# A decoder layer: x tiles scaled by diagonal products on TensorE, small rows on other queues, one value product between x tiles, roots in one ScalarE step

## The diff under test

Each x tile is no longer scaled by VectorE: VectorE makes a 128x128 diagonal matrix of the tile's 128 factors, and TensorE multiplies the tile by it in eight full products, which scale and turn it at once. The x loads are split around the first weight slab, and the small parameters are loaded from the queues of ScalarE, GpSimd and SyncE in another assignment. TensorE does the first `a` product after tile 3 and the first `g` product after tile 5; `c_raw` is turned after tile 7. The first gating step stands ahead of the memory rows' norm on ScalarE. Mean, epsilon and root of every norm are one ScalarE instruction, and before the last stores the next tile's reciprocal stands ahead of the product of the current one.

```diff
     dt_raw = sb("dt_raw", 149, [NP, 2])
-    xs0 = [sb(f"xs0_{i}", at_kb, [P, D]) for i, at_kb in enumerate((150, 154, 164.5, 168.5))]
+    scale_x = sb("scale_x", 150, [P, NT, P])
 
     lift = [sb("lift0", 160.5, [P, 2, PQ, P]), sb("lift1", 32, [P, 2, PQ, P])]
...
@@ -532,45 +532,63 @@
                 pe.wait_ge(norm.scaled, t + 1)
                 turn_tile(src, banks, (key, t))
 
-            for t in range(NT):
-                turn_rows(nx, xs0[t % 4], t, (4, 5) if t % 2 else (6, 7), "x")
-
+            def turn_scaled(t):
+
+                banks = (4, 5) if t % 2 else (6, 7)
+                pe.wait_ge(nx.scaled, t + 1)
+                take(*banks)
+                for c in range(KD):
+                    b = banks[c // 4]
+                    last = nc.tensor.matmul(bank[b][:, (c % 4) * P:(c % 4 + 1) * P], h[:, t, c * P:(c + 1) * P],
+                                            scale_x[:, t, :], start=True, stop=True)
+                    if c % 4 == 3:
+                        give(b, last, ("x", t, c // 4))
+
+            def project_in(w, i, half):
+                b = 2 * w + half
+                take(b)
+                for k in range(KD):
+                    last = nc.tensor.matmul(bank[b][:], slab[w][:, k, i * P:(i + 1) * P],
+                                            xT[:, k, half * BANK:(half + 1) * BANK],
+                                            start=(k == 0), stop=(k == KD - 1))
+                give(b, last, ("agu"[w], i, half))
+
+            for t in range(2):
+                turn_scaled(t)
             pe.wait_ge(poles_in, 16 * 3)
             pe.wait_ge(consts_ready, 3)
             for i in range(3):
                 last = turn(bank[2][:, i * NP:(i + 1) * NP], a_raw[:, i, :], NP)
             give(2, last, "a_raw")
+            for t in range(2, NT // 2):
+                turn_scaled(t)
+
+            pe.wait_ge(nx.stored, NT // 2)
+            slab_loaded(pe, 0)
+            project_in(0, 0, 0)
+            turn_scaled(4)
+            turn_scaled(5)
+            slab_loaded(pe, 1)
+            project_in(1, 0, 0)
+            turn_scaled(6)
+            turn_scaled(7)
             pe.wait_ge(late_params_in, 16 * 3)
+            take(3)
             for ri in range(2):
                 for p in range(NP):
                     o = (ri * NP + p) * CH
                     last = turn(bank[3][:, o:o + CH], c_raw[:, ri, p * P:(p + 1) * P], CH)
             give(3, last, "c_raw")
-
-
-            for n in range(2):
-                slab_loaded(pe, n)
+            pe.wait_ge(nx.stored, NT)
             for i in range(KC):
                 for half in range(2):
-                    if i == 0:
-                        pe.wait_ge(nx.stored, (half + 1) * NT // 2)
-                    for w, b in ((0, half), (1, 2 + half)):
-                        take(b)
-                        for k in range(KD):
-                            last = nc.tensor.matmul(bank[b][:], slab[w][:, k, i * P:(i + 1) * P],
-                                                    xT[:, k, half * BANK:(half + 1) * BANK],
-                                                    start=(k == 0), stop=(k == KD - 1))
-                        give(b, last, ("ag"[w], i, half))
+                    if i > 0 or half > 0:
+                        for w in range(2):
+                            project_in(w, i, half)
             slab_loaded(pe, 2)
             for i in range(KC):
                 for half in range(2):
-                    b = 4 + half
-                    take(b)
-                    for k in range(KD):
-                        last = nc.tensor.matmul(bank[b][:], slab[2][:, k, i * P:(i + 1) * P],
-                                                xT[:, k, half * BANK:(half + 1) * BANK],
-                                                start=(k == 0), stop=(k == KD - 1))
-                    give(b, last, ("u", i, half))
+                    project_in(2, i, half)
             for t in range(MT):
...
 
             x_rows = x[0].rearrange("(t p) d -> t p d", p=P)
-            for t in range(NT):
+            for t in range(NT // 2):
                 sp.dma_start(h[:, t, :], x_rows[t]).then_inc(x_in[t], 16)
-            sp.dma_start(a_raw[:, 0, :], A_re[0].rearrange("(n g) p -> n (g p)", g=2)).then_inc(poles_in, 16)
-            sp.dma_start(a_raw[:, 1, :], A_im[0].rearrange("(n g) p -> n (g p)", g=2)).then_inc(poles_in, 16)
-            sp.dma_start(dt_raw[:], log_dt[0].rearrange("(n g) -> n g", g=2)).then_inc(poles_in, 16)
-            sp.wait_ge(params_in, 16 * 9)
+            for i, w in enumerate((conv_b, conv_ln_w, conv_ln_b, ssm_D.rearrange("a g c -> a (g c)"))):
+                sp.dma_start(rows_raw[32 + 4 * i:36 + 4 * i, :],
+                             w[0].rearrange("(c p) -> c p", p=P)).then_inc(params_in, 16)
+            sp.dma_start(taps_raw[0:TAPS * KC, :], conv_w[0].rearrange("k (c p) -> (k c) p", p=P))\
+              .then_inc(params_in, 16)
             load_slab(0)
+            for t in range(NT // 2, NT):
+                sp.dma_start(h[:, t, :], x_rows[t]).then_inc(x_in[t], 16)
             load_slab(1)
-            sp.dma_start(c_raw[:, 0, :].rearrange("h (g p) -> h g p", p=NS),
-                         C_re[0].rearrange("g h p -> h g p")).then_inc(late_params_in, 16)
-            sp.dma_start(c_raw[:, 1, :].rearrange("h (g p) -> h g p", p=NS),
-                         C_im[0].rearrange("g h p -> h g p")).then_inc(late_params_in, 16)
-            sp.dma_start(par[:, 48:56], norm_ffn_w[0].rearrange("(p c) -> p c", p=P)).then_inc(late_params_in, 16)
             load_slab(2)
-            sp.wait_ge(nx.scaled, 7)
+            full(sp, ("x", 6, 1))
             sp.dma_start(mem_rows[:], mem[0].rearrange("(t p) d -> p t d", p=P)).then_inc(mem_in, 16)
...
         def _(pool):
             link = linker(pool, pool_step)
+            link(nc.gpsimd.memset(eps[:], EPS))
             link(nc.gpsimd.memset(ident[:], 0.0))
             nc.gpsimd.affine_select(out=ident[:], in_=ident[:], compare_op=ALU.not_equal, fill=1.0, base=0,
                                     pattern=[[-1, P]], channel_multiplier=1).then_inc(consts_ready, 1)
             nc.gpsimd.memset(means[:], 1.0 / DC).then_inc(consts_ready, 1)
-            for w, r in ((norm_mix_w, 0), (norm_x_w, 8), (norm_mem_w, 16), (norm_ffn_w, 24)):
-                pool.dma_start(rows_raw[r:r + KD, :], w[0].rearrange("(c p) -> c p", p=P)).then_inc(params_in, 16)
-            for i, w in enumerate((conv_b, conv_ln_w, conv_ln_b, ssm_D.rearrange("a g c -> a (g c)"))):
-                pool.dma_start(rows_raw[32 + 4 * i:36 + 4 * i, :],
-                               w[0].rearrange("(c p) -> c p", p=P)).then_inc(params_in, 16)
-            pool.dma_start(taps_raw[0:TAPS * KC, :], conv_w[0].rearrange("k (c p) -> (k c) p", p=P))\
-                .then_inc(params_in, 16)
+            pool.dma_start(a_raw[:, 0, :], A_re[0].rearrange("(n g) p -> n (g p)", g=2)).then_inc(poles_in, 16)
+            pool.dma_start(a_raw[:, 1, :], A_im[0].rearrange("(n g) p -> n (g p)", g=2)).then_inc(poles_in, 16)
+            pool.dma_start(dt_raw[:], log_dt[0].rearrange("(n g) -> n g", g=2)).then_inc(poles_in, 16)
+            for ri, c in enumerate((C_re, C_im)):
+                pool.dma_start(c_raw[:, ri, :].rearrange("h (g p) -> h g p", p=NS),
+                               c[0].rearrange("g h p -> h g p")).then_inc(late_params_in, 16)
+            pool.dma_start(par[:, 48:56], norm_ffn_w[0].rearrange("(p c) -> p c", p=P)).then_inc(late_params_in, 16)
             for ri, b in enumerate((B_re, B_im)):
...
-            pool.wait_ge(nx.scaled, NT)
+            full(pool, ("x", NT - 1, 1))
             link(nc.gpsimd.memset(shifts[:], 0.0))
...
-                act.wait_ge(norm.var, t + 1)
-                nc.scalar.activation(st[:, 1, t:t + 1], st[:, 1, t:t + 1], ACT.Sqrt).then_inc(norm.root, 1)
+                act.wait_ge(norm.squares, t + 1)
+                nc.scalar.activation(st[:, 1, t:t + 1], st[:, 0, t:t + 1], ACT.Sqrt, bias=eps[:, 0:1], scale=1.0 / D)\
+                    .then_inc(norm.root, 1)
 
             def act_scale(norm, dst, src, t, st):
                 act.wait_ge(norm.rstd, t + 1)
                 nc.scalar.activation(dst, src, ACT.Copy, scale=st[:, 2, t:t + 1]).then_inc(norm.scaled, 1)
 
+            for w, r in ((norm_mix_w, 0), (norm_x_w, 8), (norm_mem_w, 16), (norm_ffn_w, 24)):
+                act.dma_start(rows_raw[r:r + KD, :], w[0].rearrange("(c p) -> c p", p=P)).then_inc(params_in, 16)
             act.wait_ge(x_in[0], 16)
             act_squares(nx, h[:, 0, :], 0, junk_x[:], stat)
+            act.wait_ge(consts_ready, 1)
             for t in range(NT):
                 if t + 1 < NT:
                     act.wait_ge(x_in[t + 1], 16)
                     act_squares(nx, h[:, t + 1, :], t + 1, junk_x[:], stat)
                 act_root(nx, t, stat)
+
+            def conv_gates(i, half):
+                n = 2 * i + half
+                if n > 0:
```

(95 more changed lines are left out.)

## The computation

```python
def rms_norm(x, w):
    x32 = x.astype(jnp.float32)
    y = x32 * lax.rsqrt(jnp.mean(x32 * x32, axis=-1, keepdims=True) + EPS)
    return (y * w.astype(jnp.float32)).astype(x.dtype)
...
        hn = rms_norm(h, norm_mix_w[l])
        proj = hn @ w_in[l]
        conv_a = proj[..., :D_CONV]
        conv_g = proj[..., D_CONV:2 * D_CONV]
        ssm_u = proj[..., 2 * D_CONV:]
        y_conv = conformer_conv(conv_a, conv_g, conv_w[l], conv_b[l], conv_ln_w[l], conv_ln_b[l])
        y_ssm = s5_mixer(ssm_u, ssm_A_re[l], ssm_A_im[l], ssm_log_dt[l], ssm_B_re[l], ssm_B_im[l],
                         ssm_C_re[l], ssm_C_im[l], ssm_D[l], ssm_glu_w[l])
        h = h + jnp.concatenate([y_conv, y_ssm], axis=-1) @ w_out[l]
        h = h + memory_cross_attention(rms_norm(h, norm_x_w[l]), rms_norm(mem, norm_mem_w[l]),
                                       xq_w[l], xk_w[l], xv_w[l], xo_w[l])
        h = h + hierarchical_moe(rms_norm(h, norm_ffn_w[l]), router_group_w[l], router_group_b[l],
                                 router_expert_w[l], router_expert_b[l],
                                 moe_w1[l], moe_w3[l], moe_w2[l])
    return rms_norm(h, final_norm_w)
```

## Where the time went without the edit

| what | us |
|---|---|
| median of 3 executions (1420.92 to 1428.37) | 1428.15 |
| the profiled execution, its own time | 1425.3 |
| its span in the profile | 1423.6 |
| TensorE busy | 1273.8 (89%) |
| VectorE busy | 735.8 (52%) |
| ScalarE busy | 477.5 (34%) |
| GpSimd busy | 398.1 (28%) |
| memory traffic, mean over the span | 204 GB/s |
| VectorE: setup arithmetic, `ct` to the last `ph` | 34.48 to 60.4 |
| VectorE: first instruction of the convolution | 72.37 |
| VectorE: `states` of the first scan written | 238.2 |

### Profiler output for the unedited kernel

The page is one execution under the profiler, slowest core; times in us unless marked ns, Lnnn a source line. Parts: engine busy times, 40 slices in busy tenths (PEclk is TensorE's granted clock), DMA queues, the critical chain, the costliest instruction groups (busy, mean ns, idle before and its releaser), DMA issues.

```text
span 1423.6 us, 14872 instructions
## 1 busy us (share of the span) xinstructions
PE 1273.8 (89%) x5499; PEld 849.3 (60%) x5499; DVE 735.8 (52%) x988; ACT 477.5 (34%) x649; POOL 398.1 (28%) x489
## 2 busy tenths in 40 slices
PE   4999998999699998999996499999999999999990
PEld 4444447777488765888885356666545656455540
DVE  5699999738433233244535746555215553045513
ACT  3200021334422343334332035544224443144413
POOL 6087869999000000000000002322112222122210
PEclk8999997999899999999997599999999999999995
DMA  9000410332330130001016777999999999899936
GB/s 308 37 1 0 148 59 1 104 104 89 113 143 1 66 128 0 30 30 60 30 48 257 282 276 278 386 393 391 400 355 373 398 394 402 319 355 401 385 134 254
DMA packets 68234, 282.37 MB, mean 198 GB/s; under 512 B 12320, under 2 KB 20592, under 8 KB 43584
## 3 DMA queue, kind: packets, MB, share of 16 engines
q1 hardware_dynamic: 56256, 259.82, 46.9%
q0 software_dynamic: 8384, 17.21, 5.0%
q10 hardware_dynamic: 3520, 4.36, 0.8%
HBM read 260.91 MB, written 29.88 MB: 204 GB/s over the span
## 4 chain that ended last, share of the span: by engine, by line
PE 74%; DVE 13%; ACT 5%; issue 3%; DMA 3%; SPq 1%; POOL 0%; ACTq 0%; POOLq 0%; DVEq 0%
PE bank L690 11%; PE bank L692 11%; PE bank L691 11%; PE bank L560 6%; DVE raw_lo L1698 6%; PE bank L943 5%; PE bank L514 5%; PE bank L646 4%; PE bank L914 4%; PE bank L570 4%; PE bank L907 3%; PE bank L734 2%; PE bank L770 2%; ACT whi L1636 2%; PE bank L783 1%
## 5 line engine op out<-in xcount | busy, mean ns | idle before, releaser
L1698 DVE TENSOR_TENSOR raw_lo<-raw,whi 128x2048 fp32r<-128x2048 f32 x78 | 175.2, 2288 | 121.3 <-ACT whi L1636 121.1
L1296 POOL DMA_INDIRECT h_rows<-yb,rows_of_block x34 | 54.9, 1616 | 430.0 <-ACT yb L1616 430.0
L1695 DVE SCALAR_TENSOR_TENSOR yT<-conv_in,taps,yT 128x1024 f32<-128x1024 f32 x120 | 165.6, 1380 | 4.4
L1636 ACT ACTIVATE whi<-raw 128x2048 fp32r<-128x2048 f32 x78 | 144.5, 1905 | 4.9 <-DMA raw<-moe_w 4.9
L914 PE MATMUL bank<-raw,xw 128*64 128x512 f32 x576 | 130.8, 596 | 0.0
L1695 DVE SCALAR_TENSOR_TENSOR hid<-hid,gate_of_row,bank 64x512 f32<-64x512 f32 (+1 forms) x34 | 25.1, 740 | 181.1 <-PE bank L692 94.7
L560 PE MATMUL bank<-xT,slab 128*128 128x512 f32 x256 | 113.1, 605 | 1.5 <-ACTq L1389 1.5
L690 PE MATMUL bank<-whi,xw_hi 128*128 128x512 f32 x208 | 91.5, 440 | 24.3 <-DVE xw_lo L1698 24.3
L1290 POOL DMA_INDIRECT xg<-xn_rows,rows_of_block x34 | 74.8, 2201 | 95.3 <-DVE rows_of_block L1692 65.9
L1270 POOL MEMSET upper<- 128x128 f32 x1 | 0.2, 206 | 344.1 <-PE bank L692 344.1
L692 PE MATMUL bank<-whi,xw_lo 128*128 128x512 f32 x208 | 88.4, 425 | 0.0
(11 more groups left out here) (331 smaller groups left out, 2580.7 us busy)
## 6 DMA issues: line engine op xcount, KB each, us to landing
raw<-moe_w SPq DMA_DIRECT2D x192, 1024.0 KB, 17.1
h<-x SPq DMA_DIRECT2D x16, 512.0 KB, 6.9
slab<-w_in SPq DMA_DIRECT2D x3, 2048.0 KB, 14.1
slab<-xk_w SPq DMA_DIRECT2D x2, 2048.0 KB, 10.2
slab<-xv_w SPq DMA_DIRECT2D x2, 2048.0 KB, 10.0
slab<-w_out SPq DMA_DIRECT2D x2, 2048.0 KB, 8.6
w_rows<-xq_w SPq DMA_DIRECT2D x8, 512.0 KB, 3.5
h_rows<-h SPq DMA_DIRECT2D x8, 512.0 KB, 2.8
```

The source lines that it names most:

```text
L1636: nc.scalar.activation(whi[to % NHIGH][:], raw[piece % NRAW][:], ACT.Copy)\
L1695: return V.scalar_tensor_tensor(out=out, in0=a, scalar=s, in1=b, op0=op0, op1=op1)
L1698: return V.tensor_tensor(out, a, b, op)
```

## Forecast, written ahead of the run

Up to 238 us the order of TensorE and VectorE was taken to decide, later TensorE and the weight stream. Gains of 3 + 2.2 + 0.3 = 5.5 us led to a forecast of 1422.5 us, range 1415 to 1431.

## On the chip

The edit cost 0.62% of the run time.

The changed kernel took 1432.77 us in the median of 20 executions (1422.75 to 1440.03), the kernel before 1423.84 us (1419.39 to 1428.37). The ratio is 1.0062, with a 95% interval of 1.0049 to 1.0075: some 9 us slower. The profiled execution has a span of 1429.2 us, against 1423.6 us.

What follows compares the result with a forecast made beforehand.

Steps and rivals of the forecast that it cites:

- the start of the convolution counts, and not TensorE's: Before the chunk outputs: TensorE waits 5.76 us for VectorE's states, so the convolution's start counts, not TensorE's.
- TensorE begins projecting at about 19 us: Kernel start: the change lets TensorE begin the projections at about 19 us, where they began at 34.38 us.
- The projections were forecast to end 9 us earlier: Projections on TensorE: an earlier start and no gap between the halves end them about 9 us earlier.
- The small parameter c_raw, turned behind all x tiles and two products of 7 us each, is ready near 43 us: Kernel start: with diagonal products of about 1.7 us a tile, c_raw is ready near 43 us despite standing behind this work.
- VectorE's setup, which starts from it, ends near 69 us: VectorE before the convolution: setup ends near 69 us, with the gated halves there before it.
- the 3 us forecast as a gain: Convolution's start on VectorE: near 69.2 us instead of 72.37 us, counted as 3 us gained.
- the longer wait: TensorE before the chunk outputs: its other 6 us become a longer wait for the states.
- The tail (final norm and stores) gives 2.2 us: Output tiles at the end: pace falls from 1.82 to about 1.5 us, seven times, 2.2 us gained.
- the other norms 0.3 us: Norms other than the final one: some tenths gained, entered in the sum as 0.3 us.
- The strongest way to the other side: Kernel start: TensorE turns x at the lower clock, c_raw near 52 us, convolution 6 us late, about 1432 us; slower 0.10.

## Review

### Why the prediction was wrong

The main cause of the measured outcome: VectorE's setup of the state-space parameters, and with it the convolution, starts later, and TensorE waits for the result. In the profiles `c_raw` reaches VectorE 19.5 us later (53.94 against 34.48 us), the convolution starts 10.05 us later (82.42 against 72.37 us), and TensorE's wait for the first states grows from 5.76 to 13.54 us. With the two early products put back behind `c_raw`, all else as changed, the kernel took 1422.4 us, 1.0002 times the kernel before, against 1.0062 for the change. `c_raw` came late for two reasons: it was turned behind those two products of 7 us each, and the first of them started only at 30.66 us, as ScalarE's root of tile 3 stood behind the squares of tile 4, whose load came late. With that order on ScalarE alone put right, the kernel took 0.9986 times the kernel before.

The forecast of 1422.5 us was a gain of 5.5 us counted from 1428.15 us, the median of three executions of the kernel before. The median of twenty is 1423.84 us, so the start of the sum was 4.3 us too high, and that hides part of the miss: forecast was a gain of 5.5 us, measured a loss of 8.9 us.

Point by point:

- **That the start of the convolution counts, and not TensorE's.** Right. TensorE reaches the chunk outputs, which need the first scan's states, at 233.55 us against 232.69 us, yet they begin 8.6 us later. In the profiles of six kernels (before, changed, and four variants of them) with convolution starts between 72.4 and 82.4 us the chunk outputs follow 164.7 to 166.4 us later.
- **TensorE begins projecting at about 19 us.** Wrong, and this is the first step that failed: it began at 30.66 us. In ScalarE's list the root of tile 3 stood behind the squares of tile 4, and it came at 23.53 us. Tile 4's load stands behind the 2 MB slab in SyncE's queue and landed at 22.45 us, 17.4 us after its issue. Before, all x tiles were loaded ahead of the slabs. With only the root of each tile moved ahead of the next tile's squares, the first product started at 24.32 us and the kernel took 1419.9 us, 0.9986 times the kernel before. So the order on ScalarE made 6.3 of the 11.7 us. The other 5.3 us are there in that kernel too: TensorE turned its first tile only at 13.70 us, behind the small rows, which had landed at 13.1 us, the first four tiles took until 23.2 us, and the first weight slab landed at 21.3 us. The projections were forecast to end 9 us earlier; in the changed kernel they ended 1.3 us later (205.0 against 203.7 us). The Trainium skill, "DMA: Bandwidth & Descriptors", "Queues, rings and completion order", says that each DMA engine consumes the descriptors of a queue in ring order. By that rule a tile behind a slab waits for it, and the traces agree: 17.4 us from issue to landing for tile 4, and with the tiles loaded ahead of the slab its squares ran at 14.20 us and not at 22.48 us. The prediction says nothing of ScalarE's order, and so of what the split of the loads does to it.
- **The small parameter c_raw, turned behind all x tiles and two products of 7 us each, is ready near 43 us, and VectorE's setup, which starts from it, ends near 69 us.** The mechanism was seen and its products sized well (7.13 and 7.03 us), but the late start above carried through: 53.94 us. A diagonal product of a tile took 1.87 us (3.74 us for two) in place of 1.7 us, and 3.75 us for tile 3, at the lower clock (granted clock 0.51). From `c_raw` to the convolution it was 28.5 us, where the setup took 26 us before. Some 2 us of that are two pairs of VectorE steps on 128x16, which took 0.39 and 0.38 us before and 1.46 and 1.33 us now, each beside one of GpSimd's gating products on 128x512 (at 55.77 and 71.17 us); before, those products came only behind the setup. Even with the root moved, the convolution started at 76.06 us, 3.7 us later than before, with `c_raw` still behind the two products. So the 3 us forecast as a gain became a loss of 10.05 us at the convolution's start.
- **What the longer wait costs beyond itself.** Missed altogether: the prediction counted a longer wait of TensorE for the states at its own length. From the start of the chunk outputs to the output projection it was 137.8 us before and 144.9 us in the changed kernel, 7.1 us more; 5.4 us of it lie between the second and the third group of chunk outputs (46.4 against 41.0 us). Behind the second wait (2.36 us, against 0.92 us) the granted clock was 0.50 for ten microseconds, where it was 1.00. With tiles 4 to 7 loaded ahead of the slab the first wait was as long (13.52 us), the clock was 0.50 in the same place and the stretch took 145.0 us, though this profiled execution was 4 us above that kernel's median. In the three other variants the first wait was 4.9 to 10.3 us, the second 0.94 to 1.88 us, the clock there 0.97 to 1.00 and the stretch 138.5 to 140.9 us. The Trainium skill, "TensorE: Matmul & The Clock Gate", "Part 1: The HAM clock gate", says that the lower clock is the default and that activity releases it. By that rule an idle stretch can cost time in the work behind it as well, and the rows behind the second wait agree. Which of the waits, or which thin stretch, tips the clock was not isolated by a run of its own. After the first wait the clock was at 0.50 to 0.54 in all six kernels, whether it had lasted 4.9 or 13.5 us, so the difference arises later.
- **The tail (final norm and stores) gives 2.2 us, the other norms 0.3 us.** The sum came out, its terms did not. With the fused roots and the tail order alone, the kernel took 1418.7 us, 0.9977 times the kernel before (interval 0.9961 to 0.9994), and the tail shrank by 2.3 us. The products of the final norm followed each other every 1.26 us, where it was 1.82 us before and 1.5 us was forecast; over seven steps that is 3.9 us and not 2.2 us. But the first of them starts 1.4 us later behind the last scattered rows, most of it because it now stands behind the second tile's reciprocal, a cost that the prediction had left out. That the two nearly cancel is luck.
- **The strongest way to the other side** in the prediction named TensorE at the lower clock while it turns x, a convolution 6 us late, and 1432 us. The time came out there, at 1432.8 us, but by another route, which is luck as well: the convolution was 10 us late, only tile 3 of the later tiles was turned at the lower clock, and what came late was the root of that tile.

The profiles' sum: 8.6 us at the start of the chunk outputs, plus 7.1 us up to the output projection, makes 15.8 us. From there to the last scatter the changed kernel is 6.5 us shorter (1010.9 against 1017.4 us), and the tail is 3.7 us shorter (26.3 against 30.0 us), which leaves 5.6 us. The 6.5 us is not explained. The four variants, all with the fused roots, took 1010.4 to 1011.2 us for the same stretch, but the timed gain of fused roots and tail together is 3.3 us, 2.3 us of it at the tail. So about 1 us of the 6.5 us is shown to be the change's, and the rest may be of this one profile of the kernel before, whose execution took 1425.3 us, 1.5 us above the median. Nor is the tail's 3.7 us settled: in the four variants, with the same tail, it took 27.6 to 28.4 us. The 9 us rest on the timed executions, not on this pair of profiles.

### What to carry to other kernels

When loads are put in another order, walk through every engine's list up to the instruction that waits for each of them: one instruction written ahead of the one that matters (here the squares of tile 4 ahead of the root of tile 3) passes the whole delay on. Work that fills one engine's gap must not stand ahead of a small operand that a longer chain on another engine starts from; two products of 7 us filled TensorE's gap and held up the 0.4 us copies on which 190 us of VectorE's work hang. And a wait that grows on TensorE can cost more than its length, since the work behind it may run at half the clock, as it did here for ten microseconds.

### What the runs showed of the hardware

- The order of one 0.3 us ScalarE instruction was worth 11 us: 1.0062 against 0.9986 times the kernel before, with tile 4's squares starting at nearly the same time (22.48 and 22.68 us).
- Equal VectorE instructions took longer here beside larger GpSimd steps. In the first rotation of the changed kernel the four multiplications behind the scans took 0.68 to 0.70 us, beside GpSimd steps on 128x8 and 128x16. In the second they took up to 1.21 us beside steps on 128x256. The timeline of the changed kernel, VectorE and GpSimd:

```profile
291.14 1.10 DVE L1725 TENSOR_TENSOR rot_tmp<-scanned,phase 128x512 f32<-128x512 f32 x1
291.77 1.05 POOL L1203 TENSOR_TENSOR bpow<-pool_tmp 128x256 f32<-128x256 f32 x1
292.16 1.21 DVE L1725 TENSOR_TENSOR rotated<-scanned,phase 128x512 f32<-128x512 f32 x1
292.79 1.17 POOL L1204 TENSOR_TENSOR bpow<-pool_tmp 128x256 f32<-128x256 f32 x1
293.29 1.21 DVE L1725 TENSOR_TENSOR rot_tmp<-scanned,phase 128x512 f32<-128x512 f32 x1
```

  The Trainium skill, "GPSIMD Engine Reference", Specifications, says that GpSimd shares its interfaces to SBUF with VectorE, with contention for VectorE instructions that have two SBUF inputs. These have two, and the rows agree. The eight scans of the second rotation took 4.37 us in the changed kernel, beside GpSimd steps on 128x128 and 128x256, and 3.39 us before, beside steps on 128x64 and 128x128. That is 1.0 of the 1.4 us by which TensorE's second wait grew. VectorE's line in the changed kernel, then before:

```profile
285.89 4.37 DVE L1886 TENSOR_TENSOR_SCAN scanned<-rho,rotated 128x128 f32<-128x128 f32 x8
```

```profile
276.49 3.39 DVE L1855 TENSOR_TENSOR_SCAN scanned<-rho,rotated 128x128 f32<-128x128 f32 x8
```

- Small rows beside a large load may not be cheap. Between 8 and 16 us the changed kernel moved 205 GB/s at a busy share of 1.07 of the DMA engines, while `c_raw` and `b_raw` (128 KB each, in short runs) were in flight beside the slab; from 16 to 24 us it was 363 GB/s at 1.05. Before, the stretch from 8 to 16 us had 305 GB/s at 1.02. That the short runs cause the difference was not shown by a run of its own.
